# The FFN activations turned by TensorE instead of by VectorE and DRAM, in a two-model float32 kernel

### What does this kernel compute?

```python
D_MODEL = 1024; SEQ = 256; D_FF = 2816; DEPTH = 4; DEPTH_2 = 2     # D_FF_2 is 2816 too

def swiglu(x, w_in, w_out):
    gate, up = jnp.split(x @ w_in, 2, axis=-1)
    return (jax.nn.silu(gate) * up) @ w_out

# first model, layers 0 to 3
h = h + 0.5 * rms_norm(swiglu(rms_norm(h, g[0]), ffn_w_in[i, 0], ffn_w_out[i, 0]), g[1])
...                                                                # a mixer: diff, moba, nsa, diff
h = h + 0.5 * rms_norm(swiglu(rms_norm(h, g[4]), ffn_w_in[i, 1], ffn_w_out[i, 1]), g[5])

# second model, layers 0 and 1
...                                                                # a mixer
gate, up = jnp.split(h2 @ w_ffn_in[l], 2, axis=-1)
x = x + g2[:, None, :] * ((jax.nn.silu(gate) * up) @ w_ffn_out[l])
```

### Which lines change?

For each of the 11 blocks of each FFN, TensorE turns AF itself with four 128x128 transposes into one PSUM bank. Blocks 0 to 9 are turned into bank 4, in the middle (k2 = 2) of the next block's matmuls; block 10 is turned into bank 2, after the first weight half-tile of the output projection. ScalarE and VectorE make AH and AL from that bank, one block sooner in their lists than before for blocks 0 to 9, and for block 10 right after the silu and the product. VectorE's transpose, the DRAM buffer, its stores and its loads go, and so do AT and AX. The output projection waits at its start for the AL of block 9, as it writes bank 4, and at k = 20 for that of block 10.

```diff
             def ffn(st):                                          # TensorE
+                def activations_turned(jp, b):
+                    e.wait_ge(s_af, c["af"] + jp + 1)
+                    if jp >= 1:
+                        e.wait_ge(s_al, c["al"] + jp)
+                    turn(ps[:, b, :], [AF[:, jp % 2, t, j * P:(j + 1) * P] for j in range(2) for t in range(2)]
+                         ).then_inc(s_tf, 1)
...
                     for k2 in range(4):
+                        if k2 == 2:
+                            activations_turned(jp - 1, 4)
                         n = st.w0 + 4 * jp + k2
                         taken(n)
...
                 def ready(k, t):
-                    if t == 0 and k % 2 == 0:
-                        e.wait_ge(s_al, c["al"] + k // 2 + 1)
+                    if (k, t) == (0, 0):
+                        e.wait_ge(s_al, c["al"] + JP - 1)
+                    elif (k, t) == (FC - 2, 0):
+                        e.wait_ge(s_al, c["al"] + JP)

                 def hook(k, t):
+                    if (k, t) == (0, 1):
+                        activations_turned(JP - 1, 2)
...
             def ffn(st):                                          # ScalarE
-                def activations_high(jp):
-                    g = c["af"] + jp
-                    e.wait_ge(*fetched(g))
-                    e.activation(AH[:, 2 * jp:2 * jp + 2, :].rearrange("p j (t q i) -> p (j t) q i", t=2, q=4),
-                                 AX[:, g % 3, :].rearrange("p (q m i) -> p m q i", q=4, m=4), ACT.Copy).then_inc(s_ah, 1)
+                def activations_high(jp, b):
+                    e.wait_ge(s_tf, c["tf"] + jp + 1)
+                    e.activation(AH[:, 2 * jp:2 * jp + 2, :], ps[:, b, :].rearrange("p (j n) -> p j n", j=2), ACT.Copy
+                                 ).then_inc(s_ah, 1)
...
-                        if jp >= 2:
-                            activations_high(jp - 2)
+                        activations_high(jp - 1, 4)
                         split(st.w0 + 4 * jp + 9)
...
-                for jp in (JP - 2, JP - 1):
-                    split(st.w0 + 4 * jp + 10)
-                    activations_high(jp)
+                activations_high(JP - 1, 2)
                 split(st.w1 + 2)
...
             def ffn(st):                                          # VectorE
-                        if jp >= 2:
-                            activations_low(jp - 2)
+                        activations_low(jp - 1, 4)
                         split(st.w0 + 4 * jp + 9)
                     e.wait_ge(s_sg, c["sg"] + jp + 1)
                     if jp >= 2:
-                        e.wait_ge(s_at, c["at"] + jp - 1)
+                        e.wait_ge(s_tf, c["tf"] + jp - 1)
...
-                    e.transpose(AT[:, g % 2, :].rearrange("p (c j t n) -> p t j c n", c=4, j=2, t=2), AF[:, i].rearrange("p t (j c n) -> p t j c n", j=2, c=4)).then_inc(s_at, 1)
-                for jp in (JP - 2, JP - 1):
-                    split(st.w0 + 4 * jp + 10)
-                    activations_low(jp)
+                activations_low(JP - 1, 2)
...
             def ffn(st):                                          # GpSimd
-                for g in range(st.c["af"], st.c["af"] + JP):
-                    rows = turned[g % 4]
-                    e.wait_ge(s_at, g + 1)
-                    e.dma_start(rows, AT[:, g % 2, :]).then_inc(s_bw[g % 2], 16)
-                    if g >= 3:
-                        e.wait_ge(s_al, g - 2)
-                    e.wait_ge(*stored(g))
-                    for c in range(4):
-                        e.dma_start(AX[32 * c:32 * c + 32, g % 3, :].rearrange("p (q n) -> p q n", q=4),
-                                    rows[:, c * P:(c + 1) * P].rearrange("(q j) n -> j q n", q=4)).then_inc(s_br[g % 3], 16)
```

More of the change, by code:

```diff
@@ L120, in __init__, with build @@
         self.buf, self.turn, self.src, self.rows, self.free, self.after = i % 4, i // 4 + 1, src, rows, free, after
-def build(nc, a, out, mods, turned):
+def build(nc, a, out, mods):
     ctx = ExitStack()
@@ L327, in build @@
         s_al = sem("s_al")
-        s_at = sem("s_at")
-        s_bw = [sem(f"s_bw{i}") for i in range(2)]
-        s_br = [sem(f"s_br{i}") for i in range(3)]
+        s_tf = sem("s_tf")
         s_rp = sem("s_rp")
@@ L495, in build @@
                 x["AF"] = stage_sb(f"AF{k}", [P, 2, 2, S])
-                x["AT"] = stage_sb(f"AT{k}", [P, 2, 2 * S])
-                x["AX"] = stage_sb(f"AX{k}", [P, 3, 2 * S])
                 x["ACC"] = stage_sb(f"ACC{k}", [P, 3, 512])
@@ L564, in build @@
             "sg": {"ffn": JP, "ffn2": JP}, "af": {"ffn": JP, "ffn2": JP},
-            "ah": {"ffn": JP, "ffn2": JP}, "al": {"ffn": JP, "ffn2": JP}, "at": {"ffn": JP, "ffn2": JP},
+            "ah": {"ffn": JP, "ffn2": JP}, "al": {"ffn": JP, "ffn2": JP}, "tf": {"ffn": JP, "ffn2": JP},
             "ada": {"ffn": 24}, "adm": {"ffn": 1}, "row": {"ffn": 3}, "mods": {"ffn": 48}, "b": {"ffn": 48},
@@ L603, in part @@
             return x[:, h * 512:(h + 1) * 512]
[L605 to L611, removed]
         def root_of(st, t):
@@ L818, in ffn @@
             def ffn(st):
-                AH, AL, ACC = (st.t[x] for x in ("AH", "AL", "ACC"))
+                AH, AL, AF, ACC = (st.t[x] for x in ("AH", "AL", "AF", "ACC"))
                 c = st.c
+                def activations_turned(jp, b):
[4 more added lines that the diff above has]
+                         ).then_inc(s_tf, 1)
                 first_block(st, 512)
@@ L1527, in ffn @@
                 c = st.c
-                AH, SG, AX = st.t["AH"], st.t["SG"], st.t["AX"]
+                AH, SG = st.t["AH"], st.t["SG"]
                 second_rows(st)
-                def activations_high(jp):
-                    g = c["af"] + jp
-                    e.wait_ge(*fetched(g))
-                    e.activation(AH[:, 2 * jp:2 * jp + 2, :].rearrange("p j (t q i) -> p (j t) q i", t=2, q=4),
-                                 AX[:, g % 3, :].rearrange("p (q m i) -> p m q i", q=4, m=4), ACT.Copy).then_inc(s_ah, 1)
+                def activations_high(jp, b):
+                    e.wait_ge(s_tf, c["tf"] + jp + 1)
+                    e.activation(AH[:, 2 * jp:2 * jp + 2, :], ps[:, b, :].rearrange("p (j n) -> p j n", j=2), ACT.Copy
+                                 ).then_inc(s_ah, 1)
                 for jp in range(JP):
@@ L2036, in ffn, with activations_low @@
                 c = st.c
-                AH, AL, SG, AF, AT, AX, ROW = (st.t[x] for x in ("AH", "AL", "SG", "AF", "AT", "AX", "ROW"))
+                AH, AL, SG, AF, ROW = (st.t[x] for x in ("AH", "AL", "SG", "AF", "ROW"))
                 second_rows(st)
-                def activations_low(jp):
-                    v, w = (x[:, 2 * jp:2 * jp + 2, :].rearrange("p j (t q i) -> p (j t) q i", t=2, q=4) for x in (AL, AH))
+                def activations_low(jp, b):
                     e.wait_ge(s_ah, c["ah"] + jp + 1)
-                    e.tensor_tensor(v, AX[:, (c["af"] + jp) % 3, :].rearrange("p (q m i) -> p m q i", q=4, m=4),
-                                    w.bitcast(F32), ALU.subtract).then_inc(s_al, 1)
+                    e.tensor_tensor(AL[:, 2 * jp:2 * jp + 2, :], ps[:, b, :].rearrange("p (j n) -> p j n", j=2),
+                                    AH[:, 2 * jp:2 * jp + 2, :].bitcast(F32), ALU.subtract).then_inc(s_al, 1)
                 for jp in range(JP):
@@ L2527, in ffn @@
             def ffn(st):
-                ROW, AT, AX = st.t["ROW"], st.t["AT"], st.t["AX"]
+                ROW = st.t["ROW"]
                 load_for(bounds[st.k + 1])
@@ L2534, in ffn @@
                                     ).then_inc(s_b, 16)
-                for g in range(st.c["af"], st.c["af"] + JP):
-                    rows = turned[g % 4]
-                    e.wait_ge(s_at, g + 1)
-                    e.dma_start(rows, AT[:, g % 2, :]).then_inc(s_bw[g % 2], 16)
-                    if g >= 3:
-                        e.wait_ge(s_al, g - 2)
-                    e.wait_ge(*stored(g))
-                    for c in range(4):
-                        e.dma_start(AX[32 * c:32 * c + 32, g % 3, :].rearrange("p (q n) -> p q n", q=4),
-                                    rows[:, c * P:(c + 1) * P].rearrange("(q j) n -> j q n", q=4)).then_inc(s_br[g % 3], 16)
-                if st.ada:
                     for q, (l, blk) in enumerate(st.ada):
@@ L2647 @@
     mods = nc.dram_tensor("mods", (2, 6 * D), F32, kind="Internal").ap()
-    turned = nc.dram_tensor("turned", (4, P, 2 * S), F32, kind="Internal").ap()
-    build(nc, args, out, mods, turned)
+    build(nc, args, out, mods)
     r = _run(nc, [arrays], core_ids=[0])
```

### What does the profiler show before the change?

The page is one execution under the profiler, slowest core; times in us unless marked ns, Lnnn a source line. Parts: engine busy times, 40 slices in busy tenths (PEclk is TensorE's granted clock), DMA queues, the critical chain, the costliest instruction groups (busy, mean ns, idle before and its releaser), DMA issues.

```text
span 2766.8 us, 34695 instructions
## 1 busy us (share of the span) xinstructions
PE 2731.6 (99%) x12914; PEld 2230.9 (81%) x12914; DVE 1912.1 (69%) x2814; ACT 1538.2 (56%) x2662; POOL 488.6 (18%) x850
## 2 busy tenths in 40 slices
PE   9999999999999999999999999999999999999998
PEld 7888788887888788786887888788788788788787
DVE  6866777786567677667786776678754765745764
ACT  6547764654665466467654646765454544444543
POOL 3210221220012122015221211122100021010120
PEclk9999999999999999999999999999999999999999
DMA  9865487786548868761786886378665586654773
GB/s 289 294 226 185 153 276 272 226 284 220 190 128 279 277 213 272 247 207 47 235 279 230 271 271 225 113 247 285 226 219 198 186 261 230 210 192 162 236 247 114
DMA packets 381545, 617.12 MB, mean 223 GB/s; under 512 B 24480, under 2 KB 253856, under 8 KB 381120
## 3 DMA queue, kind: packets, MB, share of 16 engines
q1 hardware_dynamic: 350752, 535.02, 58.3%
q0 software_dynamic: 30480, 79.51, 8.8%
q10 hardware_dynamic: 144, 0.36, 0.0%
HBM read 584.87 MB, written 29.93 MB: 222 GB/s over the span
## 4 chain that ended last, share of the span: by engine, by line
PE 92%; DVE 3%; DMA 2%; issue 1%; ACT 1%; POOL 1%; DVEq 0%; ACTq 0%; POOLq 0%
PE ps L715 40%; PE ps L805 25%; PE ps L721 20%; PE ps L685 3%; PE ps L871 1%; DMA AX<-turned 1%; PE ps L902 1%; PE ps L774 1%; DMA turned<-AT 1%; DVE LO L1861 0%; PE ps L912 0%; PE ps L879 0%; DVE M L2006 0%; ACT SB L1594 0%; POOL AX L2544 0%
## 5 line engine op out<-in xcount | busy, mean ns | idle before, releaser
L715 PE MATMUL ps<-HI,XH 128*128 128x512 f32 x2480 | 973.4, 392 | 1.6 <-DVE LO L1866 0.8
L715 PE MATMUL ps<-LO,XH 128*128 128x512 f32 x2480 | 966.5, 390 | 0.0
L721 PE MATMUL ps<-HI,XL 128*128 128x512 f32 x2480 | 767.0, 390 | 0.5
L1861 DVE TENSOR_TENSOR LO<-RAW,HI 128x1024 fp32r<-128x1024 f32 x468 | 563.0, 1220 | 286.1 <-ACT HI L1418 283.4
L1866 DVE SCALAR_TENSOR_TENSOR LO<-RAW,GC,HI 128x512 fp32r<-128x512 f32 (+1 forms) x896 | 618.5, 742 | 162.7 <-ACT HI L1425 160.3
L1418 ACT ACTIVATE HI<-RAW 128x1024 fp32r<-128x1024 f32 x468 | 486.2, 1057 | 413.7 <-PE ps L721 195.2
L1425 ACT ACTIVATE HI<-RAW,GC 128x512 fp32r<-128x512 f32 (+1 forms) x896 | 587.1, 714 | 200.5 <-PE ps L721 173.9
L721 PEld LDWEIGHTS ps<-HI,XL 128*128 128x128 f32 x2480 | 464.0, 188 | 105.4 <-DVE XL L1902 9.8
L715 PEld LDWEIGHTS ps<-HI,XH 128*128 128x128 f32 x2480 | 466.2, 188 | 101.3 <-issue 2.2
L715 PEld LDWEIGHTS ps<-LO,XH 128*128 128x128 f32 x2480 | 466.3, 188 | 95.0
L2544 POOL DMA_DIRECT2D AX<-turned x440 | 239.7, 551 | 358.3 <-DMA turned<-AT 321.6
(11 more groups left out here) (222 smaller groups left out, 2231.2 us busy)
## 6 DMA issues: line engine op xcount, KB each, us to landing
RAW<-in_ffn_w_in SPq DMA_DIRECT2D x350, 512.0 KB, 5.1
RAW<-in_ffn_w_out SPq DMA_DIRECT2D x88, 1024.0 KB, 6.4
RAW<-in_w_ada SPq DMA_DIRECT2D x48, 1024.0 KB, 5.8
RAW<-in_w_in SPq DMA_DIRECT2D x44, 1024.0 KB, 5.1
RAW<-in_w_ffn_in SPq DMA_DIRECT2D x88, 512.0 KB, 4.9
turned<-AT POOLq DMA_DIRECT2D x110, 256.0 KB, 2.5
AX<-turned POOLq DMA_DIRECT2D x440, 64.0 KB, 3.7
RAW<-in_diff_w_in SPq DMA_DIRECT2D x24, 1024.0 KB, 5.0
```

What stands on the lines that cost most here:

```text
L715: e.matmul(ps[:, b + t, 0:nw], XH[:, k, t * P:(t + 1) * P], q[s][:, c * nw:(c + 1) * nw], start=(k == 0 and q is HI), stop=False)
L721: i = e.matmul(ps[:, b + t, 0:nw], XL[:, k, t * P:(t + 1) * P], HI[s][:, c * nw:(c + 1) * nw], start=False, stop=(k == 7))
L1861: e.tensor_tensor(LO[n % NSPLIT][:, 0:w], RAW[t.buf][:, at[1] * w:(at[1] + 1) * w], HI[n % NSPLIT][:, 0:w].bitcast(F32), ALU.subtract).the ...
```

### How fast was the old version?

| | before |
|---|---|
| time, median of 3 runs | 2768.64 us (2767.77 to 2771.58) |
| profiled execution, its own time | 2768.64 us |
| its span in the profile | 2766.8 us |
| granted TensorE clock, mean | 0.997 of full speed |
| busy: TensorE, VectorE, ScalarE, GpSimd | 99%, 69%, 56%, 18% of the span |
| chain that ended last | TensorE 92%, VectorE 3%, DMA 2% |
| DMA traffic | 617.12 MB, mean 223 GB/s |

### What happened to the run time?

| | before | after |
|---|---|---|
| time, median of 4 runs | 2768.20 us | 2811.86 us |
| lowest to highest | 2766.35 to 2771.58 us | 2811.14 to 2812.59 us |
| span of the profiled execution | 2766.8 us | 2808.9 us |
| DMA traffic | 617.12 MB | 559.40 MB |

The account below looks back on a forecast made before the run. The prediction took TensorE to bound the kernel: 2768.6 us plus 52 us for added transposes minus 7.7 us of waits given back made 2813 us, range 2803 to 2826 us.

Parts of the forecast that it names:

- The first step: Whole kernel: TensorE, busy 2731.6 of 2766.8 us, sets the end; work taken from VectorE, GpSimd and DMA lies off the path.
- The second step: TensorE's stream: 440 added transposes, 0.45 to 0.5 us per group of four, cost 50 to 55 us over 110 groups.
- The third step: Output projections: the change gives back at most 7.7 us, TensorE's listed waits for VectorE's weight remainders (LO).
- at the starts of an output projection: Place forecast for TensorE's waits for LO: five starts of an output projection, 7.7 us.
- The reason given for those waits: ScalarE and VectorE stand in their lists at an activation still on its way through DRAM, with weight splits behind it.
- no new wait would arise: At the added transposes: the product AF has half a block of matmuls, about 5.4 us, to be made in.
- about 4 us forecast: Last block of an FFN: from PSUM it should arrive some 4 us after its matmuls, early enough for the splits.

### Why was the prediction right?

The main cause is TensorE's time for the transposes. With the transposes taken out of the changed kernel and all else but their signals left, it took 2756.68 us; with them 2811.86 us: 55.2 us for 440 transposes. Against that stands what the change gives back: without the transposes the kernel ran 9.9 us faster than the kernel before beside it (2766.57 us), and 11.5 us below the 2768.20 us to which the 43.7 us refer: 55.2 - 11.5 = 43.7 us. The two medians of the kernel before lie 1.6 us apart, and the gain is known no closer than that.

- The first step was that TensorE sets the end, so that work taken from VectorE, GpSimd and DMA is worth nothing by itself. It held: VectorE lost 57 us of busy time, GpSimd 302 us and DMA 57.7 MB, and where four idle transposes per block were added to the kernel before, with everything else kept, it rose by 50.7 us to 2817.30 us. Nor did the lost work show in the gain: the changed kernel without its transposes, with that work gone, gained 9.9 us, and the kernel before with that work kept and only some splits moved gained 10.6 us.
- The second step priced the transposes by a stretch of the trace in which eight of the same kind stand between matmuls, from start to start: 0.45 to 0.5 us for a group of four, 50 to 55 us in all, 52 in the sum. It came to 0.50 us and 55.2 us. The error of 3 us is the fixed part of a group, which comes with every four here and came with eight there: doubling each group cost only 0.39 us per group more.
- The length of one record would have been the wrong price. A transpose's record is 0.272 us long, which for 440 makes 120 us; they overlap, and start 0.109 us apart. The Trainium skill, page "TensorE: Matmul & The Clock Gate", section "Part 4: PE-mode transpose", gives about 275 ns for one of 128x128 in bf16 in a kernel's context, close to the record's 272 ns in float32 here and far from the pace of 109 ns. The same section says that the full clock does not engage for transposes; here, with groups of four and matmuls on both sides, the mean granted clock of the changed kernel was 0.999, and the 12 starts behind a group were 0.231 us apart.
- The third step took the gain as at most 7.7 us, the sum in the list of waits. This is the step that was off: 9.9 to 11.5 us came back by the runs, and 11.1 us by the lengths of the output projections. A listed wait starts at the end of the matmul's record (0.39 us long, with a modelled end), while the stream's pace is 0.23 us, so each of the five is listed about 0.16 us too short, and about 0.13 us more is lost behind it. A sixth FFN lost 0.28 us that the list does not have. Nor do the waits lie at the starts of an output projection, as was forecast: they come 17 to 19 us behind them, at the seventh of the 22 weight half-tiles (in FFN 3 at 636.88 us, where the projection began at 618.11 us). One wait, listed at 1.99 us, was followed by eight matmuls at 0.427 us instead of 0.227, at a granted clock of 0.50, which cost 1.6 us more. The Trainium skill, page "TensorE: Matmul & The Clock Gate", section "Part 1: The HAM clock gate (the "warmup" mystery)", names 1.2 and 2.4 GHz as the two levels, set by how busy the engine has been. The slow pace is that of the lower level, 512 columns at 1.2 GHz being 0.427 us, and the fast one, 0.227 us, lies 0.014 us over 512 columns at 2.4 GHz.
- The reason given for those waits was right: ScalarE and VectorE, each in order, stood at activations still on their way through DRAM, with weight splits behind. Moving only the activation splits of the last two blocks of each FFN six weight half-tiles later in the kernel before brought 2755.92 us, 10.6 us less, with the DRAM path kept.
- That no new wait would arise held: after the change the output projection waits for no operand, and the waits for LO that grew from 0.8 to 2.4 us in sum lie ahead of the first transposes of AF. ScalarE reads the last block's transposed activations some 3.6 us after that block's last matmul starts (636.40 after 632.82), against about 4 us forecast.

The two errors, 3 us too little cost and 2 to 4 us too little gain, went opposite ways. That the sum of 2813 us lay nearer to 2811.86 us than either term did to its own size is luck.

### What carries over to other kernels?

Where TensorE sets the end, as here at 99% busy, moving a transposition onto it costs its pace in the stream, however idle the relieved engines become; price it from start to start in a like stretch, change-over included, and not by record lengths. Before a path is replaced because an engine waits on it, ask whether the engine merely stands at it too early: here a later place in the lists gave back as much (10.6 us) as the new path (9.9 us without its transposes), without the 55 us that they cost. What a wait costs is read from the length of the stage, since the list of waits left out the slower matmuls behind the gap.

### Not expected of the hardware

- A gap of about 2 us in TensorE's stream was once followed by eight matmuls at about half the pace, 0.427 us apart (granted clock 0.50 from 943.3 to 946.7 us), while the gap of 2.29 us in FFN 3 was not: there the starts are 0.23 us apart again after two matmuls, at a granted clock of 1.00. It is the same in the mixers: behind a gap of 1.55 us the granted clock was 0.50 in the kernel before (284.6 to 287.6 us) and 1.00 at the same place in the changed kernel (290.0 to 293.0 us). What tells them apart is open.
- Behind a group of four transposes the next 12 starts took 2.767 us, behind eight 2.730 us, undisturbed 2.72 us. Why is open.
